# A two-layer gated-convolution and pooling trunk on eight cores: first roots, first weight chunks and the second tile's last tokens in another order

## What was changed

The roots of the first tile's four parts move from GpSimd (add, then power) to ScalarE (Ln, then Exp), whose first table is now that of Ln, and a Silu on one column (WS) follows after the last squares of tile two. On GpSimd the loads of the first block (chunk C, w_u, w_pool, chunks H and ZB) stand together, with no root between them. The row of gains is loaded by ScalarE's queue; the third part of the second tile's x (its last 128 tokens) is asked for when chunk C has landed. VectorE copies out three of the turned parts of tile one. The two WP of the first block come ahead of its AH, BU ahead of BZ; in the later ones of the first tiles WP moves forward too. The second tile's first projection begins with the columns of its first two parts, as the first tile's already did. Two hunks that only declare a tile of one column and four semaphores are left out.

```diff
--- before.py
+++ after.py
@@ -74,6 +74,11 @@
     return l == 0 and i < 2
 
 
+def root_before(l, i):
+
+    return (l, i) == (0, 0)
+
+
 def blocks_of(l, i):
 
     return (1, 2, 3, 0) if (l, i) == (DEPTH - 1, NT - 1) else (0, 1, 2, 3)
@@ -135,12 +140,13 @@
         chunks = [oms[n[k]:n[k + 1]] for k in range(places)]
         group(("BU", l, j, i))
         group(("AC", l, j, i))
-        if maps and maps[0] > 0:
+        if maps:
             put(("WP",) + maps + (0,))
         group(("AH", l, j, i))
+        if maps:
+            put(("WP",) + maps + (1,))
         put(("AT", l, j, i))
         if maps and maps[0] > 0:
-            put(("WP",) + maps + (1,))
             if j < NJ - 1:
                 put(("LU", l + 1, j + 1, 0))
             if j == NJ - 2:
@@ -151,11 +157,7 @@
         group(("BZ", l, j, i))
         for s in chunks.pop(0):
             group(s)
-        if maps and maps[0] == 0:
-            put(("WP",) + maps + (0,))
         group(("AZ", l, j, i))
-        if maps and maps[0] == 0:
-            put(("WP",) + maps + (1,))
         put(*[("UH",) + b for b in following.pop(0)])
         group(("BP", l, j, i))
         group(("AB", l, j, i))
@@ -196,12 +198,12 @@
     def first_block():
 
         group(("AC", 0, 0, 0))
-        put(("TR", 0, 0, 1))
+        put(("TR", 0, 0, 1), ("WP", 0, 0, 0), ("WP", 0, 0, 1))
         group(("AH", 0, 0, 0))
-        put(("TR", 0, 1, 1), ("WP", 0, 0, 0), ("WP", 0, 0, 1), ("AT", 0, 0, 0))
+        put(("TR", 0, 1, 1), ("AT", 0, 0, 0))
+        group(("BU", 0, 0, 0))
         group(("BZ", 0, 0, 0))
         put(("TR", 0, 2, 1))
-        group(("BU", 0, 0, 0))
         put(*[("UH",) + b for b in following.pop(0)])
         group(("AC", 0, 0, 1))
         group(("AH", 0, 0, 1))
@@ -218,18 +220,20 @@
         group(("AB", 0, 0, 1))
 
     put(("LX", 0, 0, 0), ("LX", 0, 0, 1), ("UH",) + blocks[0])
-    put(("GB", 0, 0, 0), ("WM", 0, 24, 0))
+    put(("GB", 0, 0, 0), ("WM", 0, 20, 0))
     early(1, 0)
     early(0, 0)
-    put(("LQ", 0, Q_C, 0), ("LQ", 0, Q_H, 0))
+    put(("LQ", 0, Q_C, 0), ("LU", 0, 0, 0), ("LP", 0, 0, 0), ("LQ", 0, Q_H, 0), ("LQ", 0, Q_ZB, 0))
+    put(("TR", 0, 1, 0), ("WM", 0, 8, 0))
     early(2, 0)
+    put(("TR", 0, 0, 0), ("WM", 0, 14, 0))
     early(3, 0)
-    put(("TR", 0, 1, 0), ("WM", 0, 10, 0), ("TR", 0, 0, 0), ("WM", 0, 16, 0), ("LU", 0, 0, 0), ("LP", 0, 0, 0))
-    early(0, 1)
-    put(("TR", 0, 2, 0), ("WM", 0, 12, 0), ("TR", 0, 3, 0), ("WM", 0, 24, 0), ("LQ", 0, Q_ZB, 0))
+    put(("PQ", 0, 0, 1), ("TR", 0, 2, 0), ("WM", 0, 16, 0), ("TR", 0, 3, 0), ("WM", 0, 24, 0))
+    put(("PR", 0, 0, 1), ("XT", 0, 0, 1), ("LQ", 0, Q_Z, 0))
     early(1, 1)
-    put(("LQ", 0, Q_Z, 0), ("LQ", 0, Q_B, 0))
+    put(("LQ", 0, Q_B, 0))
     early(2, 1)
+    put(("WS", 0, 0, 0))
     put(("LU", 0, 1, 0), ("LP", 0, 1, 0), ("LW", 0, 1, 0))
     due.append([7, ("LU", 0, 2, 0)])
     due.append([8, ("LW", 0, 2, 0)])
@@ -303,7 +307,9 @@
     nSilu = count("AZ", "BZ")
     nPQ = count("PQ")
     nXT = count("XT")
-    nTR = count("TR")
+    turned_by_dve = [("TR", 0, 1, 0), ("TR", 0, 0, 0), ("TR", 0, len(PARTS[0]) - 1, 0)]
+    nTR = {s: n + 1 for n, s in enumerate(s for s in plan if s[0] == "TR" and s not in turned_by_dve)}
+    nPR = {s: n + 1 for n, s in enumerate(s for s in plan if s[0] == "PR" and not root_before(s[1], s[3]))}
     nWP = count("WP")
     nLU = count("LU")
     nOM, total = {}, 0
@@ -330,6 +336,7 @@
     opening = {}
     for s in projected:
         opening.setdefault((s[1], s[3]), s)
+    split = (projected[0], opening[(0, 1)])
     nG = {s: n + 1 for n, s in enumerate(groups)}
     NB = 8
     NPRE, NPOST = len(nPQ), len(nOR)
...
@@ -531,6 +543,10 @@
 
             return (d_wut, 16 * (j + 1)) if l > 0 else (d_wut0[j], 16)
 
+        def copied_by(s):
+
+            return (xs_copied_dve, turned_by_dve.index(s) + 1) if s in turned_by_dve else (xs_copied, nTR[s])
+
         def wait_drained(e, s):
 
             kind, l, b, i = s
@@ -547,7 +563,7 @@
             elif kind == "WP":
                 e.wait_ge(*map_copied(l, b, i))
             elif kind == "TR":
-                e.wait_ge(xs_copied, nTR[s])
+                e.wait_ge(*copied_by(s))
             else:
                 e.wait_ge(og_done, nOM[s])
 
@@ -560,14 +576,14 @@
                     if kind == "LX":
                         if i == 2:
                             e.wait_ge(d_wa[1], 16)
-                        if i == 0:
-                            e.dma_start(out=grow_of, in_=gains[0, 0, 0:1, :]).then_inc(d_grow, 16)
+                        if i == 1:
+                            e.dma_start(out=par_sb[:], in_=par[:, :]).then_inc(d_par, 16)
                         for p in ((1, 0, 2, 3) if i == 0 else range(len(PARTS[i]))):
+                            if (p, i) == (2, 1):
+                                e.wait_ge(d_w0[Q_C], 16)
                             slot = PARTS[i][p][2]
                             at = 0 if slot is None else HALO + SUB * slot
                             e.dma_start(out=x_of(p, i), in_=x_in[at:at + PARTS[i][p][1], :]).then_inc(d_x[i][p], 16)
-                        if i == 0:
-                            e.dma_start(out=par_sb[:], in_=par[:, :]).then_inc(d_par, 16)
                     elif kind == "LG" and p == 0:
                         e.wait_ge(xt_done, max(nXT[t] for t in turned if t[1] == l - 1))
                         e.dma_start(out=gpre_sb[:], in_=gains[l, 0, :, :]).then_inc(d_gpre, 16)
@@ -619,20 +635,20 @@
                 def wait_part(l, p, i):
 
                     if by_pe(l, i):
-                        e.wait_ge(xs_copied, nTR[("TR", l, p, i)])
+                        e.wait_ge(*copied_by(("TR", l, p, i)))
                     else:
                         e.wait_ge(*turn_of(("XT", l, p, i)))
 
                 def project(s, q):
                     l, j, i = s[1:]
                     if s == opening[(l, i)]:
-                        for p in range(len(PARTS[i]) - (s == projected[0])):
+                        for p in range(len(PARTS[i]) - (s in split)):
                             wait_part(l, p, i)
                     weights(l, j, q)
                     b = free_bank(s)
                     w = WIDTHS[i]
                     f = first_in(l, j, i) if q == Q_U else {Q_C: first_conv, Q_H: first_conv}.get(q, first_out)(l, i)
-                    if s == projected[0]:
+                    if s in split:
                         last = PARTS[i][-1][0]
                         for k in range(KC):
                             e.matmul(b[:, f:last], lhsT=win_sb[j][:, q, k, :], rhs=xs_of(l, i)[:, k, f:last],
@@ -741,8 +757,9 @@
 
             @block.scalar
             def _(e):
+                e.dma_start(out=grow_of, in_=gains[0, 0, 0:1, :]).then_inc(d_grow, 16)
                 e.wait_ge(ones_set, 1)
-                e.activation(out=warm_sb[:], in_=ones_sb[:, 0:1], func=AF.Square)
+                e.activation(out=warm_sb[:], in_=ones_sb[:, 0:1], func=AF.Ln)
                 for s in plan:
                     kind, l, b, i = s
                     fc, fo, w = first_conv(l, i), first_out(l, i), WIDTHS[i]
@@ -757,7 +774,19 @@
                             e.wait_ge(x_added, x_added_by(("OX", 0, b, i)))
                         e.activation(out=squares_sb[0:rows, :], in_=x_of(b, i), func=AF.Square, scale=1.0 / 32,
                                      accum_out=pre_sb[0:rows, nPQ[s] - 1, 0:1]).then_inc(pre_summed, 1)
-                    elif kind == "TR":
+                    elif kind == "PR" and root_before(l, i):
+                        n = nPQ[("PQ", l, b, i)]
+                        st = pre_sb[0:PARTS[i][b][1], n - 1, :]
+                        e.wait_ge(pre_summed, n)
+                        if n == 1:
+                            e.wait_ge(eps_set, 1)
+                        e.activation(out=st[:, 1:2], in_=st[:, 0:1], func=AF.Ln,
+                                     bias=eps_sb[0:PARTS[i][b][1], :]).then_inc(pre_ln, 1)
+                        e.wait_ge(pre_ln, n)
+                        e.activation(out=st[:, 2:3], in_=st[:, 1:2], func=AF.Exp, scale=-0.5).then_inc(pre_rstd_act, 1)
+                    elif kind == "WS":
+                        e.activation(out=warm_sb[:], in_=ones_sb[:, 0:1], func=AF.Silu)
+                    elif kind == "TR" and s not in turned_by_dve:
                         at, rows, _ = PARTS[i][b]
                         e.wait_ge(group_done, nG[s])
                         e.activation(out=xs_of(l, i)[:, :, at:at + rows], in_=turn_bank(s)[:, :, 0:rows],
@@ -857,7 +886,10 @@
                         n = nXT[s]
                         rows = PARTS[i][b][1]
                         q = nPQ[("PQ", l, b, i)]
-                        e.wait_ge(pre_rstd, q)
+                        if root_before(l, i):
+                            e.wait_ge(pre_rstd_act, q)
+                        else:
+                            e.wait_ge(pre_rstd, nPR[("PR", l, b, i)])
```

(15 more changed lines are left out.)

## What the kernel has to compute

```python
def reference(x, pre_norm, w_in, conv_w, conv_b, w_pool, pool_scale, w_out, post_norm):
    A = CONV_WIDTH_CH                                  # 512
    P = POOL_WIDTH_CH                                  # 512
    for l in range(DEPTH):                             # 2 layers, x is (2, 8192, 1024) float32
        hn = rmsnorm(x, pre_norm[l])                   # x * rsqrt(mean(x * x) + 1e-6) * g
        proj = jnp.einsum('bsd,dc->bsc', hn, w_in[l])
        b_a = proj[..., 0:A]
        c_a = proj[..., A:2 * A]
        h_a = proj[..., 2 * A:3 * A]
        z_a = proj[..., 3 * A:4 * A]
        u_b = proj[..., 4 * A:4 * A + P]
        z_b = proj[..., 4 * A + P:4 * A + 2 * P]
        y_a = b_a * causal_depthwise_conv3(c_a * h_a, conv_w[l], conv_b[l])
        y_a = y_a * jax.nn.silu(z_a)
        y_b = multiscale_pool(u_b, w_pool[l], pool_scale[l]) * jax.nn.silu(z_b)
        y = jnp.concatenate([y_a, y_b], axis=-1)
        out = jnp.einsum('bsc,cd->bsd', y, w_out[l])
        x = x + rmsnorm(out, post_norm[l])
    return x
```

## Baseline

| | before |
|---|---|
| time, median of 3 runs (lowest to highest) | 478.49 us (478.39 to 478.59) |
| the profiled execution: its own time | 478.87 us |
| its span on the slowest core, core 6 (all cores) | 477.3 us (476.2 to 477.3) |
| busy TensorE / VectorE / ScalarE / GpSimd | 466.9 / 332.3 / 202.2 / 193.5 us |
| mean granted TensorE clock of the cores | 0.996 to 0.999 |
| chain that ended last | TensorE 94%, DMA 1%, ScalarE 1%, GpSimd 1%, VectorE 1% |
| squares of one part of x (L758), mean | 1.05 us |
| rate of the loads from 9 to 14 us | 324 GB/s |
| loads issued from 14 to 20 us, issue to landing | 5.3 us (win), 5.7 us (w_u), 5.3 us (w_pool) |
| one projection's 8 matmuls of 128 columns, in the chain | 0.45 us |
| one projection's 8 matmuls of 384 or 402 columns, in the chain | 1.36 us |

### Profiler output for the unedited kernel

One profiled execution on the slowest core, in us unless ns is written; L12 is line 12 of the kernel. 1 busy time (PEld: TensorE's weight loads), 2 busy tenths in 40 slices (PEclk: granted clock), 3 DMA queues, 4 the chain that ended last, 5 costly groups with the idle time before them and its releaser, 6 DMA issues.

```text
span 477.3 us, 9731 instructions; the slowest of 8 cores (476.2 to 477.3 us)
## 1 busy us (share of the span) xinstructions
PE 466.9 (98%) x2690; PEld 256.6 (54%) x2690; DVE 332.3 (70%) x495; ACT 202.2 (42%) x438; POOL 193.5 (41%) x358
## 2 busy tenths in 40 slices
PE   7999999999999999999999999999999999999995
PEld 4855555555554444555555565555555444455552
DVE  3465677869776776777677778768677567666766
ACT  5653444444434442654344434334443433333335
POOL 3734333564624452453244335425543343232120
PEclk9999999999999999999999999999999999999999
DMA  7899996391100004133979377212321022101114
GB/s 214 160 155 215 213 171 105 101 266 33 24 2 22 23 2 88 30 67 60 155 128 145 68 130 131 69 49 67 89 69 45 22 66 68 46 0 46 44 45 177
DMA packets 37927, 43.09 MB, mean 90 GB/s; under 512 B 29137, under 2 KB 29265, under 8 KB 37362
## 3 DMA queue, kind: packets, MB, share of 16 engines
q0 software_dynamic: 4752, 17.04, 22.7%
q1 hardware_dynamic: 33122, 25.43, 19.2%
HBM read 44.23 MB, written 8.39 MB: 110 GB/s over the span
## 4 chain that ended last, share of the span: by engine, by line
PE 94%; DMA 1%; issue 1%; ACT 1%; POOL 1%; DVE 1%; DVEq 0%; SPq 0%; ACTq 0%; POOLq 0%
PE bank L643 69%; PE bank L737 23%; DMA xh_sb<-x_in 1%; PE bank L659 1%; PE bank L697 1%; PE bank L670 1%; DVE xt L867 0%; ACT sz L803 0%; POOL pre L1034 0%; ACT squares L758 0%; POOL pre L1037 0%; PE bank L716 0%; POOL win L1008 0%; PE bank L638 0%; ACT xs L763 0%
## 5 line engine op out<-in xcount | busy, mean ns | idle before, releaser
L643 PE MATMUL bank<-xs,win 128*128 128x384 bf16 (+5 forms) x1920 | 345.1, 337 | 1.0 <-ACT xs L763 0.7
L643 PEld LDWEIGHTS bank<-xs,win 128*128 128x128 bf16 x1920 | 186.6, 98 | 149.7 <-issue 2.1
L737 PE MATMUL bank<-wout,y 128*128 128x512 bf16 x504 | 117.6, 379 | 0.0
L1092 POOL TENSOR_TENSOR y<-c,sz 128x384 bf16<-128x384 f32 (+2 forms) x40 | 43.8, 1094 | 153.2 <-DVE c L898 135.5
L737 PEld LDWEIGHTS bank<-wout,y 128*128 128x128 bf16 x504 | 49.3, 98 | 55.0
L966 DVE TENSOR_TENSOR og<-bank,gpost 128x512 f32<-128x512 f32 x63 | 43.1, 688 | 50.1 <-ACT squares L820 49.3
L781 ACT ACTIVATE c<-ch,par_sb 128x384 f32<-128x384 f32 (+2 forms) x40 | 29.2, 730 | 110.7 <-DVE ch L880 110.6
L820 ACT ACTIVATE squares<-bank 128x512 bf16<-128x512 f32 x63 | 37.5, 595 | 81.8 <-PE bank L737 81.5
L891 DVE SCALAR_TENSOR_TENSOR c<-ch,par_sb,c 128x384 f32<-128x384 f32 (+2 forms) x80 | 51.5, 644 | 21.0 <-ACT c L781 16.8
L867 DVE SCALAR_TENSOR_TENSOR xt<-x_sb,pre,gpre 128x1024 bf16<-128x1024 f32 x32 | 41.0, 1282 | 10.4 <-POOL pre L1037 6.8
L803 ACT ACTIVATE sz<-bank 128x384 f32<-128x384 f32 (+2 forms) x80 | 39.5, 503 | 14.2 <-PE bank L643 14.1
(11 more groups left out here) (66 smaller groups left out, 235.2 us busy)
## 6 DMA issues: line engine op xcount, KB each, us to landing
x_sb<-x_in SPq DMA_DIRECT2D x16, 512.0 KB, 9.1
o<-x_sb SPq DMA_DIRECT2D x15, 512.0 KB, 2.6
win<-w_in POOLq DMA_DIRECT2D x7, 768.0 KB, 13.7
wout<-w_out POOLq DMA_DIRECT2D x4, 1024.0 KB, 23.3
win<-w_in POOLq DMA_DIRECT2D x7, 512.0 KB, 9.3
win<-w_in POOLq DMA_DIRECT2D x5, 256.0 KB, 6.5
og<-w_u POOLq DMA_DIRECT2D x4, 256.0 KB, 9.1
gpost<-gains SPq DMA_DIRECT2D x2, 512.0 KB, 12.6
```

The source lines that it names most:

```text
L643: mm = e.matmul(b[:, f:w], lhsT=win_sb[j][:, q, k, :], rhs=xs_of(l, i)[:, k, f:w], start=(k == 0), stop=(k == KC - 1))
L737: mm = e.matmul(bank[0:rows, :], lhsT=y_of(l, i)[:, k, at:at + rows], rhs=wout_sb[:, h, k, :], start=(k == order[0]), stop=(k == order[-1]))
L1092: e.tensor_tensor(out=y_of(l, i)[:, b, fo:w], in0=c_sb[n % 2][:, fo:w], in1=sz_sb[z % 3][:, fo:w], op=ALU.mult).then_inc(ya_done, 1)
```

## Timing with the edit

New time over old: 1.017, so slower.

| | before | changed |
|---|---|---|
| median of 6 runs each | 478.54 us | 487.22 us |
| changed over before | | 1.017, 95% interval 1.0152 to 1.0189 |
| profiled execution: its own time | 478.87 us | 486.83 us |
| its span on the slowest core (all cores) | 477.3 us (476.2 to 477.3) | 485.3 us (483.8 to 485.3) |
| busy TensorE | 466.9 us | 466.9 us |

A forecast was written before the change was run, and what follows sets the result against it. TensorE hardly stops after the second tile's first projection, so the change is worth the shift of that projection's end: 29.1 us before and after, two us won at the start being spent in ScalarE's queue. Predicted 478.3 us, range 477.0 to 479.5 us.

The forecast's parts named there:

- The gain at the start: First weight chunk lands near 14.5 us instead of about 17.9 us; first projection begins near 17.3 us instead of 19.40 us.
- When the late tokens are asked for: Second tile's last 128 tokens of x are asked for only at 14.6 us; the first chunk lands near 14.5 us.
- How long they take: Late tokens take 5 us as a short transfer, land near 19.5 us; their squares end near 20.6 us.
- What stands behind them on ScalarE: Table load 1.28 us, c 0.49, turned-token copy 1.01, map copies 1.08; pooled projection at 24.5 us, TensorE stands 2.8 us.
- The clock: No clock term was given for TensorE; two projections behind its stand were put at 2.7 us.
- The sum: From 24.5 us: two projections 2.7 us, gate 0.5, last copy 1.01, remaining 128 columns 0.45, ending near 29.1 us.

## Review

### Why the prediction was wrong

The forecast was no change (478.3 us): two microseconds won at the start, two given back in ScalarE's queue. Measured were 487.22 us against 478.54 us. The main cause is the request for the second tile's last 128 tokens of x, put off until the first weight chunk has landed: without that one wait, and with all else of the change in place, the kernel took 478.10 us against 478.92 us before (ratio 0.9994, 0.9978 to 1.0010), and the wait alone, put into the kernel before, cost 5 us (483.84 us).

- The gain at the start: right. The first projection was to move to 17.3 us and moved to 16.47 us on the slowest core. It was worth nothing, as TensorE then stood at another wait, ahead of the pooled projection.
- When the late tokens are asked for: wrong by 1.6 us. They are asked for when the first weight chunk has landed. I had it land at 14.5 us, it landed at 16.2 us: it was asked for 1.1 us sooner than before (9.5 us), but took 6.6 us.
- How long they take: the step that failed. I took 5 us, from weight loads on GpSimd's queue, which had the DMA engines at that time (5.3 us in the kernel before). The tokens are on SyncE's queue, and their 512 KB took 8.2 us: for the first 3.9 us the DMA engines served weight chunks that were queued already (share 108.7%) and x moved 0.01 MB. With those chunks held back the same request took 3.3 to 6.4 us over the cores, for 7.7 to 8.7 us in the changed kernel. So the squares ended at 25.7 us and not at 20.6 us.
- What stands behind them on ScalarE: right. Table load, c, turned tokens and two maps were put at 3.9 us and took 4.0 us; the pooled projection began at 29.7 us instead of 24.5 us. That TensorE would stand there was seen, 2.8 us were given, 8.4 us were measured. Moving the late squares and the table load behind the copies on ScalarE, and nothing else, brought the time to 483.15 us, about half of the loss.
- The clock: left out. The sum had the two projections at 2.7 us, their time at the full clock. While TensorE stood 8.4 us the granted clock fell from 1.00 to 0.50 (1.2 GHz), and they took 5.5 us; timed in the same way they take 2.9 us where the clock stays at 1.00. With matmuls of no use in the gap it stayed at 1.00 and the kernel took 485.06 us, some 2 us less.

The sum then closes on the traces: the second tile's first projection was to end at 29.1 us and ended at 37.7 us. 5.2 us of that are the late start of the pooled projection (1.6 us the later request, 3.2 us the longer transfer), 2.6 us the slow pair behind it. The last 0.7 us are the turning and copy ahead of the remaining 128 columns, put at 1.5 us: they took 2.2 us, part of them at a lowered clock (0.83), and 1.9 us in the kernel without the wait, at 1.00. Behind that point 0.6 us are given back, half of it a stand of 0.31 us near 72 us that is gone; otherwise TensorE is without a gap up to its last matmul, and the span grew by 8.0 us. Two things stay open: how the 5 us of the wait alone are shared by ScalarE's queue, a weight chunk that landed late there and the clock, and how the 3 us between them and the whole change (8 us) are shared by the table load, the changed order and the clock. The range was too narrow on the slow side: with both transfers put too short (by 1.6 and 3.2 us), every other stage waits behind them in order, and the clock was not in it.

### What to carry to other kernels

A load that is made to wait for another one lands at the sum of two transfers, and the second has to be priced with everything that the first one's queue still holds, not by the issue-to-landing time of other loads on another queue. Before a load is put off, look at what stands behind its first reader in each engine's queue; here the squares of 128 tokens held up copies of maps that had been ready for over 9 us when they began. A gap on TensorE can cost more than its length, as the granted clock may fall in it (8.4 us of standing were followed by two projections that took 2.6 us more), so price what runs right behind it at both levels.

### What the runs showed of the hardware

Two queues did not share the DMA engines evenly when one was ahead. Before the change, from 9 to 14 us, SyncE's x loads had 100.2% and GpSimd's weights 2.1%, though two chunks were asked for from 10.6 us on. In the changed kernel, from 16.24 to 20.1 us, it was the other way round, 0.6% against 108.7%; only after that did both move, 38.8% and 57.7%. The Trainium skill, "DMA: Bandwidth & Descriptors", section "Queues, rings and completion order", says that each DMA engine takes turns between its queues packet by packet. The stretch after 20.1 us agrees (from 20 to 22 us 85 packets of x and 84 of weights); the 3.9 us before it do not look like turns, and as x moved within 2.8 us of its request where no weights were queued, a fixed start-up time does not explain them. What does was not tried.

The table load took 1.28 us between two operations of ScalarE, and the next one began 0.01 us after it.
